# One chunk of one expert in each slab of down weights, so that four output blocks of an expert pair finish together

**Profiler page.** The page is one execution under the profiler, slowest core; times in us unless marked ns, Lnnn a source line. Parts: engine busy times, 40 slices in busy tenths (PEclk is TensorE's granted clock), DMA queues, the critical chain, the costliest instruction groups (busy, mean ns, idle before and its releaser), DMA issues.

```text
span 735.9 us, 8590 instructions
## 1 busy us (share of the span) xinstructions
PE 691.2 (94%) x3412; PEld 394.8 (54%) x3412; DVE 227.2 (31%) x404; ACT 144.2 (20%) x209; POOL 11.8 (2%) x14
## 2 busy tenths in 40 slices
PE   5999999999999899999999999997999999899793
PEld 3887889887787635435435435432543543443341
DVE  2645434445554501411311321230240150131024
ACT  2563433334444000100100100100100010010005
POOL 0000000000000000000000000000000000000005
PEclk9999999999999999999999999999999999999997
DMA  9899951054956379999999999999999999999962
GB/s 294 278 365 293 322 171 58 1 172 171 376 205 227 165 260 392 427 416 389 426 423 405 426 425 413 414 422 421 415 425 420 415 426 423 401 426 426 414 248 114
DMA packets 62085, 244.80 MB, mean 333 GB/s; under 512 B 7280, under 2 KB 11248, under 8 KB 45552
## 3 DMA queue, kind: packets, MB, share of 16 engines
q1 hardware_dynamic: 61392, 244.26, 84.4%
q10 hardware_dynamic: 672, 0.26, 0.2%
HBM read 242.40 MB, written 2.10 MB: 332 GB/s over the span
## 4 chain that ended last, share of the span: by engine, by line
PE 61%; SPq 22%; DMA 9%; DVE 3%; issue 2%; ACT 2%; ACTq 0%; DVEq 0%
SPq L332 22%; PE bank L546 13%; PE bank L560 10%; PE bank L385 8%; PE bank L387 8%; PE bank L386 8%; DMA slot<-in_w_up 7%; PE bank L525 5%; PE bank L572 1%; DMA slot<-in_w_in 1%; PE bank L435 1%; DVE picked L1012 1%; PE bank L445 1%; PE bank L417 1%; PE bank L454 1%
## 5 line engine op out<-in xcount | busy, mean ns | idle before, releaser
L546 PE MATMUL bank<-slot,picked 128*64 128x512 f32 x1024 | 224.5, 594 | 13.9 <-DMA slot<-in_w_up 8.2
L546 PEld LDWEIGHTS bank<-slot,picked 128*64 128x64 f32 x1024 | 74.4, 137 | 157.1 <-issue 157.0
L560 PE MATMUL bank<-slot,act_cols 128*64 128x512 f32 x512 | 115.2, 597 | 0.0
L834 DVE TENSOR_TENSOR w_lo<-slot,w_hi 128x1024 fp32r<-128x1024 f32 x64 | 78.3, 1225 | 106.9 <-ACT w_hi L656 106.9
L385 PE MATMUL bank<-w_hi,tr_hi 128*128 128x512 f32 x256 | 102.6, 401 | 2.7 <-DVE tr_lo L827 2.5
L387 PE MATMUL bank<-w_hi,tr_lo 128*128 128x512 f32 x256 | 100.6, 393 | 0.0
L386 PE MATMUL bank<-w_lo,tr_hi 128*128 128x512 f32 x256 | 100.5, 392 | 0.0
L656 ACT CAST w_hi<-slot 128x1024 fp32r<-128x1024 f32 x64 | 67.0, 1048 | 101.2 <-PE bank L387 94.7
L1059 DVE SCALAR_TENSOR_TENSOR act_rows<-bank,slot_scale,silu 128x512 f32<-128x512 f32 x8 | 6.0, 751 | 230.9 <-ACT silu L746 230.9
L525 PEld LDWEIGHTS bank<-pick,u 128*128 128x128 f32 x576 | 67.2, 194 | 18.3 <-issue 13.6
L525 PE MATMUL bank<-pick,u 128*128 128x128 f32 x576 | 71.7, 281 | 2.8 <-DVE picked L1012 2.8
(11 more groups left out here) (129 smaller groups left out, 298.2 us busy)
## 6 DMA issues: line engine op xcount, KB each, us to landing
slot<-in_w_gate SPq DMA_DIRECT2D x64, 1024.0 KB, 21.9
slot<-in_w_up SPq DMA_DIRECT2D x64, 1024.0 KB, 24.2
slot<-in_w_down SPq DMA_DIRECT2D x64, 1024.0 KB, 19.4
slot<-in_w_out SPq DMA_DIRECT2D x16, 1024.0 KB, 5.1
slot<-in_w_in SPq DMA_DIRECT2D x15, 1024.0 KB, 11.9
xs<-in_x SPq DMA_DIRECT2D x4, 512.0 KB, 10.1
out_y<-slot SPq DMA_DIRECT2D x4, 512.0 KB, 3.9
slot<-in_w_in SPq DMA_DIRECT2D x2, 512.0 KB, 8.9
```

The source lines that it names most:

```text
L546: last = nc.tensor.matmul(bank[which][e * CAP:(e + 1) * CAP, :], picked[i][:, kk, e * CAP:(e + 1) * CAP], slot[slabs[e]][:, k * BLK:(k + 1 ...
L560: last = nc.tensor.matmul(bank[2 + 2 * half + n][e * CAP:(e + 1) * CAP, :], act_cols[:, c, e * CAP:(e + 1) * CAP], slot[s][:, at:at + BLK] ...
L834: nc.vector.tensor_tensor(w_lo[:, h], slot[j % MIX_SLOTS][:, h * HALF:(h + 1) * HALF], w_hi[:, h].bitcast(f32), ALU.subtract).then_inc(lo_ ...
```

**Starting point.**

| what | value |
|---|---|
| time, median of 3 runs (range) | 736.35 us (735.33 to 736.43) |
| profiled execution: its time, its span | 738.03 us, 735.9 us |
| busy, share of the span: TensorE | 691.2 us, 94% |
| VectorE | 227.2 us, 31% |
| ScalarE | 144.2 us, 20% |
| GpSimd | 11.8 us, 2% |
| moved by DMA | 244.80 MB, mean 333 GB/s |
| waits of gate and up products for slabs, 300 to 700 us | 8.2 us (up) and 5.8 us (gate) |

**Task.**

```python
def _hier_moe(h, w_group_router, ..., w_gate, w_up, w_down):
...
    a = jnp.einsum('nd,edf->nef', hf, w_gate)      # (256, 2048) x (16, 2048, 512)
    v = jnp.einsum('nd,edf->nef', hf, w_up)
    act = jax.nn.silu(a) * v * combine[:, :, None]
    out = jnp.einsum('nef,efd->nd', act, w_down)   # w_down (16, 512, 2048)
...
        x = x + _hier_moe(h2, ...)
    return _rmsnorm(x, g_final)
```

**Patch.** The view of the down weights is rearranged: a slab now holds one chunk of one expert in all 2048 columns, 8 KB for each partition in one piece, where it held two pieces of 4 KB. TensorE takes the slabs in pairs and, for each chunk, makes the products of all four blocks and both experts; the four blocks are complete after the last chunk. Gather 2 of the next pair moves from ahead of the down products to behind them, and the scatters of blocks 0 and 1 no longer stand between down products. ScalarE waits for the last slab of the pair before each of its four casts.

```diff
-        down_v = w_down.rearrange("(q e) (c p) (n m) -> q n c p e m", e=2, p=P, n=2)
+        down_v = w_down.rearrange("(q e) (c p) m -> q c e p m", e=2, p=P)
...
                     if k < 4 * NB:
                         src = (gate_v, up_v)[k % 4 // 2][bass.ds(pairs + i, 1), k // 4, k % 2]
-                        dst = slot[s][:]
                     else:
-                        src = down_v[bass.ds(pairs + i, 1), (k - 4 * NB) // FC, k % FC].rearrange("q p e m -> p (q e) m")
-                        dst = slot[s][:].rearrange("p (e m) -> p e m", e=2)
+                        src = down_v[bass.ds(pairs + i, 1), (k - 4 * NB) // 2, k % 2]
...
-                    if k < 4 * NB:
-                        src = src.rearrange("q p m -> p (q m)")
-                    sp.dma_start(dst, src).then_inc(slot_full[s], 16)
+                    sp.dma_start(slot[s][:], src.rearrange("q p m -> p (q m)")).then_inc(slot_full[s], 16)
...
-            def down(half, chunks, first, turn):
-
-                for c in chunks:
-                    s = slot_of(first + 4 * NB + half * FC + c)
-                    slab_in(first + 4 * NB + half * FC + c, turn)
-                    for n in range(2):
+            def down(first, turn):
+
+                for c in range(FC):
+                    slabs = [slot_of(first + 4 * NB + 2 * c + e) for e in range(2)]
+                    for e in range(2):
+                        slab_in(first + 4 * NB + 2 * c + e, turn)
+                    for n in range(NB):
                         for e in range(2):
-                            at = (e * 2 + n) * BLK
-                            last = nc.tensor.matmul(bank[2 + 2 * half + n][e * CAP:(e + 1) * CAP, :],
+                            last = nc.tensor.matmul(bank[2 + n][e * CAP:(e + 1) * CAP, :],
                                                     act_cols[:, c, e * CAP:(e + 1) * CAP],
-                                                    slot[s][:, at:at + BLK], start=c == 0, stop=c == FC - 1)
-                    last.then_inc(slot_free[s], 1)
+                                                    slot[slabs[e]][:, n * BLK:(n + 1) * BLK], start=c == 0, stop=c == FC - 1)
+                            if n == NB - 1:
+                                last.then_inc(slot_free[slabs[e]], 1)
...
                 gather_next(pair, 1)
+                read_out(pair, U_ACT)
+                down(first, turn)
                 gather_next(pair, 2)
-                read_out(pair, U_ACT)
-                down(0, range(FC), first, turn)
-                down(1, (0,), first, turn)
                 scatter(pair, 0)
-                down(1, (1,), first, turn)
                 scatter(pair, 1)
-                down(1, range(2, FC), first, turn)
                 gather_next(pair, 3)
                 scatter(pair, 2)
                 scatter(pair, 3)
...
                 for n in range(NB):
-                    end = first + 4 * NB + (n // 2 + 1) * FC - 1
+                    end = first + PAIR_SLABS - 1
                     act.wait_ge(slot_free[slot_of(end)], freed(end, turn))
```

**Predicted.** Transfers bound the last gate and up products before, TensorE's 58.5 us pairs after: 736.35 - 1.7 (transfer gain left) + 4.2 (later tail) = 738.9 us. Predicted 739.0 us, range 737.0 to 741.8; slower 0.78.

**After the run.** New time over old: 1.0057, so slower.

| | before | after |
|---|---|---|
| time, median (range) | 736.35 us (734.85 to 736.43) | 740.5 us (739.61 to 742.34) |
| ratio of the times | | 1.0057, 95% interval 1.0031 to 1.0082 |
| profiled execution: span | 735.9 us | 737.4 us |
| end of the last gate and up products, counted from the first one | 438.8 us | 438.4 us |
| from there to the end of the span | 39.7 us | 43.7 us |

The kernel got slower by 4.15 us, about 0.6%. The two rows that follow the spans say where: the stretch in which the experts are worked through is as long as before, and all that is lost is lost behind the last gate and up products.

The account below looks back on a forecast made before the run.

Parts of the forecast that it names:

- Before, transfers set the end of the last gate and up products: Expert stage: seven TensorE pairs plus 27.7 us would end at 679.2 us; they end at 696.2, so transfers bind.
- Contiguous slabs save 5 to 7 us over seven pairs: Down-slab transfers: if 4 KB pieces cause the 405 GB/s rate, 8 KB pieces save roughly 0.7 to 1 us a pair.
- The serial part costs 2.2 us in a pair: Behind the down products: gather 2, its copy, the lows and four scatters run in series, 2.2 us more a pair.
- TensorE then binds and 1.7 us of gain remain: Expert stage: TensorE needs 58.5 us a pair, ending at 694.5 us; 1.7 us of the transfers' gain remain.
- The part behind these products gets 4.2 us longer: Tail: GpSimd's squares need block 0 added up, about 4.2 us later against the gate products; last squares and scalings follow.
- 738.9 us in sum: Whole kernel: 736.35 - 1.7 + 4.2 = 738.9 us, given as a prediction of 739.0 us.
- If the rate does not rise, about 740.5 us: Whole kernel: the case where the down slabs' transfer rate does not rise, ending at about 740.5 us.
- The way to the other side: Whole kernel: serial part costs a pair only 1 us or so, transfers gain 7, end about 734.5 us; faster 0.08.

**Why the prediction was right.**

The main cause: with all four blocks of a pair complete at once, ScalarE, VectorE and TensorE have to cast, subtract, scatter and add one after the other, with no down products left to run beside them. That makes a pair 2.2 us longer on TensorE (58.5 instead of 56.3 us) and the part behind the last gate and up products 3.9 us longer (43.7 instead of 39.7 us). When these last products end is set by the later of two limits, counted here from the first gate product:

| limit | before | after |
|---|---|---|
| transfers | 438.8 us, measured | 426.7 us, measured with the new slabs in the old order |
| TensorE without waits for slabs | 421.9 us (7 x 56.32 + 27.69) | 437.3 us (7 x 58.52 + 27.69), 438.4 measured |

So the new slabs took 12.1 us off the limit that bound, the longer pairs put 15.4 us on the other, and the end stayed where it was. What is left is the longer part behind it. The times of the four kernels with old or new slabs and order:

| down slabs | blocks in halves, scatters among the products | four blocks at once |
|---|---|---|
| 4 KB pieces, both experts | 736.8 us (the kernel before) | 741.3 us |
| 8 KB pieces, one expert | 724.7 us (it multiplies by the wrong parts of the weights) | 740.5 us (the change; 736.35 for before beside it) |

The 724.7 us cannot be had like this by a correct kernel, as four of the new slabs complete no block.

- *Before, transfers set the end of the last gate and up products.* Right. With only the slab layout changed, in the old order, the time fell to 724.67 us, and these products ended 426.7 us after the first instead of 438.8.
- *Contiguous slabs save 5 to 7 us over seven pairs.* Too small: the layout alone gave 12.1 us, and the bytes moved 424 us after the first gate product show 8.7 us (177.6 MB instead of 173.9); where the rest comes from is not shown. The rate of before had been read in one late window of 405 GB/s; in others it was 377 and 390. Nor is it all the size of the pieces: with 4 KB pieces in the new order 175.6 MB had moved, so 2.0 MB (4.7 us) go with the size, and 1.7 MB (4.0 us) had come back with the new order. The Trainium skill, page "Perfetto Trace Analysis", section "DMA Optimizations", says that going from 2 KB to 4 or 8 KB can raise throughput; this case's traces agree in direction, about 410 GB/s while 4 KB pieces move in the new order and 424 with 8 KB. The error did not reach the sum, since all gain beyond the first 1.5 us (438.8 - 437.3) is cut off by TensorE.
- *The serial part costs 2.2 us in a pair.* Right: 58.52 - 56.32 = 2.2 us, of which 2.05 us are three new standstills of TensorE, two of them for additions of VectorE and the longest, 1.38 us, for its first difference. That this part sets the length was then shown: with two differences of VectorE moved ahead of one copy, and nothing else, a pair took 57.0 us and the kernel 727.84 us.
- *TensorE then binds and 1.7 us of gain remain.* Right in kind: not one product waits for a slab after the change, and with the old slabs in the new order the time is 741.26 us, the same within the intervals. Of the 1.7 us only 0.4 us were seen in the profile (438.4 against 438.8 us), because TensorE's clock fell once, which costs 1.15 us (410.8 us for seven pairs, where 7 x 58.52 is 409.6).
- *The part behind these products gets 4.2 us longer, because GpSimd needs block 0 added up and that comes 4.2 us later.* The size is right, 3.9 us, and so is the chain: it runs through GpSimd's sums and ScalarE's passes in the profile after the change. The reading of what moved was not: block 0 is added up 6.8 us later (22.9 instead of 16.1 us behind the gate and up products), but GpSimd starts only 4.1 us later, because before the change block 0 had lain ready while GpSimd waited about 2.7 us for the weights of the norm. That the two came near each other is luck in part. With GpSimd's squares left out, 2.9 us of the 3.9 went away. About 1.1 us stayed: VectorE's last addition starts 2.2 us later (30.4 instead of 28.2 us behind the gate and up products), and ScalarE's last pass follows it 0.9 us closer than before the change.
- *738.9 us in sum.* Measured 740.5 us, inside the range. By the profile's terms the sum is -0.4 + 3.9 = +3.5 us, where -1.7 + 4.2 = +2.5 was forecast; the fallen clock, 1.15 us, is about that difference. The measured one is 4.15 us, with an interval from 2.3 to 6.0 us.
- *If the rate does not rise, about 740.5 us.* The time fits (741.26 us with 4 KB pieces, beside 736.78), but the reason given does not: transfers did not bind there either, as no product waited for a slab.
- *The way to the other side: a serial part of 1 us, 7 us from the transfers, 734.5 us.* The serial part was 2.2 us. (The forecast's other terms would give 736.35 - 7 + 4.2 = 733.6 us.) The kernel with the two differences moved forward is that case: its pairs are 0.7 us longer than before, and it takes 727.84 us, 0.9896 of the kernel before.

**What to carry to other kernels.**

Before crediting a faster transfer, work out when each of the two resources alone would be done, over the whole stretch and not for one round. In the late pairs of the kernel before, a pair took 59.9 us behind the transfers where TensorE alone needed 56.3, which looks like 3.6 us to gain in each; but the slabs loaded ahead carried the first pairs, and over the whole stretch the two limits lay 16.9 us apart (438.8 and 421.9). Seven pairs longer by 2.2 us took 15.4 us of that. Products that finish in stages hide the casts, scatters and additions of what is complete, so when a layout makes everything finish at once, look for what can be put in front of the critical wait: here the order of three VectorE lines was worth 12 to 13 us. And follow the first finished block to its last reader: GpSimd's chain in the last norm had been nearly free only because block 0 was early.

**What the runs showed of the hardware.**

TensorE's granted clock fell from 2.4 to 1.2 GHz (0.50) for about 3 us in one pair of the changed kernel, in windows of 1 us (behind the length first TensorE's busy time, granted clock third from the end):
```profile
538.00:539.00 1.00, 0.00 (x0) 0.00 (x0) 1.00 (x2) 0.00 (x0) 0.00 (x0) 1.00 1.05 442
539.00:540.00 1.00, 0.83 (x4) 0.67 (x4) 0.78 (x3) 0.00 (x0) 0.00 (x0) 1.00 0.99 418
540.00:541.00 1.00, 0.59 (x3) 0.26 (x2) 1.00 (x2) 0.59 (x1) 0.00 (x0) 0.98 0.99 418
541.00:542.00 1.00, 1.00 (x3) 0.69 (x3) 0.38 (x2) 0.00 (x0) 0.00 (x0) 0.50 1.01 426
```
Ahead of it TensorE had stood still for 1.38 us and once more for 0.41 us, and was busy otherwise. The gather that ran at 1.2 GHz took 2.89 us instead of 2.05. The same standstills occur in every pair of that kernel and mostly leave the clock alone; but each of the three profiles with them (the change, the change with the old slabs, the change without GpSimd's squares) has such a fall among its pairs, the second of them two, and none of the three without them (before, before with the new slabs, the change with the differences first) has one. What decides in which pair it comes is not shown. The page "TensorE: Matmul & The Clock Gate" of the Trainium skill, section "Part 1: The HAM clock gate (the "warmup" mystery)", ties the clock to how busy TensorE has been of late; the trace agrees in that the fall follows the idle stretch.

After the change, with 8 KB pieces, the transfers ran at 416 to 432 GB/s in every window of 4 us from 8 to 440 us after the first gate product. The Trainium skill, page "DMA: Bandwidth & Descriptors", section "Where 436 GB/s comes from", derives 435.2 GB/s as the ceiling of the SBUF ports; the trace stays just below it in windows of 4 us, while a single window of 1 us, as the first of those above, can read 442.
